# Quartered row reloads, tables loaded ahead of waits, weights one product later, and scores asked for one head ahead

**Profile.** How to read it: one execution, slowest core, us unless ns; L and a number is a source line. 1 busy time by engine, 2 the same in 40 slices (tenths; PEclk the granted TensorE clock), 3 DMA queues, 4 the chain that set the end, 5 groups by cost and what they waited for, 6 DMA issues and landing times.

```text
span 2694.5 us, 29914 instructions
## 1 busy us (share of the span) xinstructions
PE 1799.3 (67%) x10772; PEld 1222.2 (45%) x10772; DVE 1461.3 (54%) x4012; ACT 712.0 (26%) x1606; POOL 721.4 (27%) x650
## 2 busy tenths in 40 slices
PE   8998897469986666799776565677756433333333
PEld 6877686346753444576555443444645100000000
DVE  1047102346557757665553357776535777576764
ACT  1245301022345544521212235553212101010100
POOL 0000000223223223332222222333313444344441
PEclk9999898789998888899888787777978566655556
DMA  4420245879998767899989899889999999999997
GB/s 164 141 94 1 94 165 180 320 286 390 420 422 335 294 220 309 360 420 420 421 354 381 288 421 367 335 348 366 417 338 421 421 420 421 393 396 420 421 422 297
DMA packets 133890, 882.74 MB, mean 328 GB/s; under 512 B 15728, under 2 KB 22256, under 8 KB 31344
## 3 DMA queue, kind: packets, MB, share of 16 engines
q0 software_dynamic: 92880, 673.75, 61.8%
q1 hardware_dynamic: 24448, 171.37, 16.6%
q10 hardware_dynamic: 16416, 35.72, 4.0%
HBM read 860.80 MB, written 19.98 MB: 327 GB/s over the span
## 4 chain that ended last, share of the span: by engine, by line
PE 37%; DMA 37%; DVE 13%; issue 6%; ACT 5%; POOL 2%; ACTq 0%; SPq 0%; DVEq 0%; POOLq 0%
DMA uv<-in_exp_uv,idx 19%; PE psum L575 17%; PE psum L851 7%; DMA kT<-in_exp_uv,idx 7%; PE psum L871 5%; DMA xs<-hx 4%; DVE uv L1500 4%; PE psum L589 3%; DMA srch<-scs 3%; DMA v<-in_exp_uv,idx 2%; DMA scs<-work 1%; ACT L1152 1%; POOL uv L549 1%; DMA w<-in_wts 1%; ACT L889 1%
## 5 line engine op out<-in xcount | busy, mean ns | idle before, releaser
L549 POOL DMA_INDIRECT uv<-in_exp_uv,idx x492 | 555.0, 1128 | 1598.9 <-PE psum L851 973.7
L1500 DVE CUSTOM_DVE_ANT_0 uv<-uv,xs 128x1024 f32<-128x1024 f32 x492 | 594.9, 1222 | 340.3 <-DMA uv<-in_exp_uv,idx 284.6
L851 PE MATMUL psum<-uv,wst 128*32 128x512 f32 x1968 | 434.5, 834 | 395.9 <-DVE wst L1482 368.6
L575 PE MATMUL psum<-xn,w 128*128 128x256 f32 (+1 forms) x3072 | 598.2, 355 | 28.5 <-DMA w<-in_wts 15.1
L575 PEld LDWEIGHTS psum<-xn,w 128*128 128x128 f32 x3072 | 520.4, 197 | 129.4 <-issue 53.8
L851 PEld LDWEIGHTS psum<-uv,wst 128*32 128x32 f32 x1968 | 76.8, 134 | 567.3 <-DVE wst L1482 415.5
L851 PE MATMUL psum<-v,wst 128*32 128x512 f32 x288 | 200.8, 887 | 98.1 <-DVE wst L1482 98.0
L1152 ACT ACTIVATE small<-small 128x4 f32<-128x4 f32 x160 | 32.8, 205 | 778.9 <-DVE small L1500 777.8
L889 ACT ACT_TABLE_LOAD x78 | 100.1, 1283 | 400.0 <-DVE srch L1440 244.4
L851 PE MATMUL psum<-kT,wst 128*32 128x512 f32 x140 | 114.7, 970 | 39.3 <-DVE uv L1489 31.5
L1500 DVE CUSTOM_DVE_ANT_0 v<-v,xs 128x1024 f32<-128x1024 f32 x72 | 87.6, 1220 | 73.7 <-DMA v<-in_exp_uv,idx 36.4
(11 more groups left out here) (183 smaller groups left out, 2500.2 us busy)
## 6 DMA issues: line engine op xcount, KB each, us to landing
w<-in_wts SPq DMA_DIRECT2D x144, 1024.0 KB, 9.3
xs<-hx ACTq DMA_DIRECT2D x20, 512.0 KB, 13.2
w<-in_caches SPq DMA_DIRECT2D x8, 1024.0 KB, 9.7
uv<-in_exp_uv,idx POOLq DMA_INDIRECT x492, 17.7
srch<-scs ACTq DMA_DIRECT2D x40, 128.0 KB, 7.6
scs<-work ACTq DMA_DIRECT2D x16, 256.0 KB, 8.5
u<-in_keys SPq DMA_DIRECT2D x3, 1024.0 KB, 9.1
hx<-y ACTq DMA_DIRECT2D x5, 512.0 KB, 7.6
```

Source lines behind the costliest of these rows:

```text
L549: nc.gpsimd.indirect_dma_start(out=uv[SLOT[m]], out_offset=None, in_=exp_uv, in_offset=bass.IndirectOffsetOnAxis(ap=idx[k % IDX_RING][:, 4 ...
L575: last = nc.tensor.matmul(bank(n)[:, part * T:(part + 1) * T], wslot[position(n) % W_RING][:, k, part * P:(part + 1) * P], rows_of[:, k, : ...
L851: last = nc.tensor.matmul(psum[32 * j:32 * j + 32, s, :], wst[k % 2][:, j, :], uv[SLOT[item_of(4 * k + j)]][:, D + s * 512:D + (s + 1) * 512],
L1500: nc.vector.tensor_tensor_reduce(row, row, xs[:, j, :], 1.0, 0.0, ALU.mult, ALU.add, a_dot[k % 2][:, j:j + 1]).then_inc(dots, 1)
```

**Old kernel.**

- time, median of 3: 2696.63 us (2691.56 to 2697.8)
- the profiled execution: 2696.58 us, its span 2694.5 us
- busy: TensorE, VectorE: 1799.3 us (67%), 1461.3 us (54%)
- busy: ScalarE, GpSimd: 712.0 us (26%), 721.4 us (27%)
- DMA: 882.74 MB, mean 328 GB/s
- the chain that ended last: TensorE 37%, DMA 37%, VectorE 13%, issue 6%
- table loads on ScalarE, lines 889 and 1152: 78 and 94, 1283 ns each
- granted clock, mean: 0.803 of full

**Reference program.**

```python
def one(xt):                                      # 128 tokens, normalised rows
    q = (xt @ w_pq).reshape(PEER_BLOCK, PEER_HEADS, 2, D_KEY_HALF)
    s = jnp.einsum('thpd,hpkd->thpk', q, sub_keys).astype(jnp.float32)
    ts, ti = lax.top_k(s, PEER_TOPK)              # 8 heads, 2 halves, top 16 of 128
    cand_s = (ts[:, :, 0, :, None] + ts[:, :, 1, None, :]).reshape(PEER_BLOCK, PEER_HEADS, PEER_TOPK * PEER_TOPK)
    cand_i = (ti[:, :, 0, :, None] * N_KEYS + ti[:, :, 1, None, :]).reshape(PEER_BLOCK, PEER_HEADS, PEER_TOPK * PEER_TOPK)
    best_s, best_j = lax.top_k(cand_s, PEER_TOPK) # 16 of 256
    idx = jnp.take_along_axis(cand_i, best_j, axis=-1)
    g = jax.nn.softmax(best_s, axis=-1)
    u = expert_u[idx]
    act = jax.nn.gelu(jnp.einsum('thkd,td->thk', u, xt).astype(jnp.float32))
    w = (g * act).astype(xt.dtype)
    return jnp.einsum('thk,thkd->td', w, expert_v[idx])
```

**Change tried.** Loads of scores (piece 0 of a search) leave the count of pieces and may run up to two heads ahead of the search; a head counts as known one `pay` after it was scored. The reload of a tile's rows is cut into quarters with a semaphore each, and a quarter may be asked once the last product that reads it is done, from item 124 + j of the tile before. ScalarE's functions load their table before the wait instead of after it. VectorE makes the weights of four items after the next item's product instead of before it. `HOLD`, the credit taken away at a tile's start, goes from 5 to 3. The `exp_and_log()` call is moved ahead of the waits in the same way in `root` and in both attention parts, and the other `own_table` calls get their sets' full names; of these repeats one is shown.

```diff
@@ -140,17 +140,20 @@
     def __init__(self, gather, search):
         self.gather, self.search = gather, search
         self.i, self.due, self.held = 0, 0.0, 0
-        self.scored, self.route, self.piece = 0, 0, 0
+        self.scored, self.known, self.asked, self.route, self.piece = 0, 0, 0, 0, 1
 
     def go_on(self):
         pieces = 0
         while True:
-            if self.route < self.scored and pieces < 2 and self.i >= TOPK * (self.route - 2) + 3 * self.piece - 3:
+            if self.asked < min(self.known, self.route + 2):
+                self.search(self.asked, 0)
+                self.asked += 1
+            elif self.route < self.asked and pieces < 2 and self.i >= TOPK * (self.route - 2) + 3 * self.piece - 3:
                 self.search(self.route, self.piece)
                 self.piece += 1
                 pieces += 1
                 if self.piece == PIECES:
-                    self.route, self.piece = self.route + 1, 0
+                    self.route, self.piece = self.route + 1, 1
             elif self.i < min(int(self.due), TOPK * self.route):
                 if self.i == PER_TILE * (self.held + 1):
                     self.held += 1
@@ -164,6 +167,7 @@
     def pay(self, cost):
         self.due += cost * GATHERS_PER_US
         self.go_on()
+        self.known = self.scored
         self.due = min(self.due, self.i + 4.0)
 
     def close(self):
@@ -174,7 +178,7 @@
 
 
 GATHERS_PER_US = 0.40
-HOLD = 5
+HOLD = 3
 COST_GLU = (7, 7, 5)
 COST_CONV = (5, 5, 4)
 COST_ATTEND = (5, 6, 6)
@@ -442,7 +446,8 @@
     spread_ps = psum[:, 7, 0:32].rearrange("p (j k c) -> p j k c", j=4, k=2)
 
     keys_in, gffn_in, head_ready = sem("keys_in"), sem("gffn_in"), sem("head_ready")
-    consts_in, hist_in, xT_in, x_in, xs_in = [sem(n) for n in ("consts_in", "hist_in", "xT_in", "x_in", "xs_in")]
+    consts_in, hist_in, xT_in, x_in = [sem(n) for n in ("consts_in", "hist_in", "xT_in", "x_in")]
+    xs_in = [sem(f"xs_in{j}") for j in range(4)]
     sc_stored, sc_landed = [[sem(f"{n}{s}") for s in range(2)] for n in ("sc_stored", "sc_landed")]
     w_landed = [sem(f"w_landed{s}") for s in range(W_RING)]
     uv_landed = [sem(f"uv_landed{s}") for s in range(SLOTS)]
@@ -889,7 +894,9 @@
                 nc.scalar.preload_act_table_set(table[0])
 
         def own_table(name):
-            table[0] = name
+            if table[0] != name:
+                table[0] = name
+                nc.scalar.preload_act_table_set(name)
 
         def square(s, src, n):
             if s >= 2:
@@ -926,10 +933,10 @@
         def glu_out(g, j):
             n = block_number(g, GLU + j)
             T = T_OF[g]
+            own_table("sigmoid_and_others")
             act.wait_ge(blk_ps, n + 1)
             if j >= 2:
                 act.wait_ge(blk_dve, emptied(n - 2))
-            own_table("sigmoid")
             nc.scalar.activation(sq[j % 2][:, 0:T], bank(n)[:, T:2 * T], ACT.Sigmoid).then_inc(gate_ready, 1)
 
         @front.part
@@ -1105,6 +1112,7 @@
                 for c in range(2):
                     last = nc.scalar.activation(xn[g][:, 4 * c:4 * c + 4, t * P:(t + 1) * P], psum[:, 5 + c, :].rearrange("p (c t) -> p c t", c=4), ACT.Copy)
                 last.then_inc(x2T_done, 1)
+                stored[0] += 1
 
         @front.part
         def query_out(g, h):
@@ -1137,25 +1145,36 @@
                     act.wait_ge(best_ready, n - 1)
                 act.dma_start(sc[n % 2].rearrange("p m k -> p (m k)"), scs[h, :, tile, :]).then_inc(sc_landed[n % 2], 16)
             elif piece == 3:
+                exp_and_log()
                 act.wait_ge(best_ready, n + 1)
-                exp_and_log()
                 nc.scalar.activation(ex, bs, ACT.Exp, bias=nb, accum_out=esum).then_inc(exp_ready, 1)
+
+        stored, loaded = [0], [0]
+
+        def reload(pieces):
+
+            while loaded[0] < pieces:
+                tile, j = divmod(loaded[0], 4)
+                act.wait_ge(hx_stored[tile], 32)
+                if tile >= 1:
+                    act.wait_ge(dots, PER_TILE * (tile - 1) + H_AT + j + 1)
+                for a in range(4):
+                    act.dma_start(xs[32 * a:32 * a + 32, j, :], hx[tile * P + 32 * j:tile * P + 32 * j + 32, D:2 * D]).then_inc(xs_in[j], 16)
+                loaded[0] += 1
 
         def gather(i):
             tile, q = divmod(i, PER_TILE)
             if i % 4 == 0 and i > 0:
                 k = i // 4 - 1
+                own_table("gelu_apprx_tanh_and_others")
                 act.wait_ge(dots, 4 * k + 4)
                 if k >= 2:
                     act.wait_ge(diag_ready, k - 1)
-                own_table("gelu")
                 nc.scalar.activation(a_act[k % 2], a_dot[k % 2], ACT.Gelu_apprx_tanh).then_inc(acted, 1)
+            if q > H_AT and tile + 1 < stored[0]:
+                reload(4 * (tile + 1) + q - H_AT)
             if q == 0 and tile < TILES:
-                act.wait_ge(hx_stored[tile], 32)
-                if tile >= 1:
-                    act.wait_ge(dots, PER_TILE * tile)
-                for a in range(4):
-                    act.dma_start(xs[32 * a:32 * a + 32, :, :], hx[tile * P:(tile + 1) * P, D:2 * D].rearrange("(j t) n -> t j n", j=4)).then_inc(xs_in, 16)
+                reload(4 * (tile + 1))
             if (q == 7 and tile >= 1) or i == GATHERS + 1:
                 act.wait_ge(y_done, tile)
                 act.dma_start(y_s if tile == TILES else y_p[(tile - 1) * P:tile * P, :], uv[SLOT[h_item(tile - 1)]][:, 0:D]).then_inc(y_stored, 16)
@@ -1468,36 +1487,40 @@
                 nc.vector.tensor_copy(res[n % IDX_RING], spread_ps[:, :, 1, :]).then_inc(sp_done, 1)
                 nc.vector.tensor_copy(idx[n % IDX_RING].rearrange("p (j c) -> p j c", j=4), spread_ps[:, :, 0, :]).then_inc(idx_ready, 1)
 
+        def weights(k):
+            n = k // 4
+            dve.wait_ge(acted, k + 1)
+            dve.wait_ge(sp_done, n + 1)
+            did(nc.vector.tensor_tensor(w4, a_act[k % 2], res[n % IDX_RING][:, :, k % 4], ALU.mult))
+            settled()
+            if k >= 2:
+                dve.wait_ge(v_used, k - 1)
+            nc.vector.tensor_tensor(wst[k % 2], cols[:, None, C_I32:C_I32 + 32].to_broadcast([P, 4, 32]), w4[:, :, None].to_broadcast([P, 4, 32]),
+                                    ALU.mult).then_inc(diag_ready, 1)
+
         def gather(i):
             tile, q = divmod(i, PER_TILE)
-            if i % 4 == 0 and i > 0:
-                k = i // 4 - 1
-                n = k // 4
-                dve.wait_ge(acted, k + 1)
-                dve.wait_ge(sp_done, n + 1)
-                did(nc.vector.tensor_tensor(w4, a_act[k % 2], res[n % IDX_RING][:, :, k % 4], ALU.mult))
-                settled()
-                if k >= 2:
-                    dve.wait_ge(v_used, k - 1)
-                nc.vector.tensor_tensor(wst[k % 2], cols[:, None, C_I32:C_I32 + 32].to_broadcast([P, 4, 32]), w4[:, :, None].to_broadcast([P, 4, 32]),
-                                        ALU.mult).then_inc(diag_ready, 1)
             if (q == 5 and tile >= 1) or i == GATHERS + 1:
                 m = h_item(tile - 1)
                 dve.wait_ge(v_used, 32 * tile)
                 dve.wait_ge(uv_landed[SLOT[m]], landed_in_slot(m))
                 both = uv[SLOT[m]][:, 0:D].rearrange("p (s n) -> p s n", s=2)
                 nc.vector.tensor_tensor(both, both, acc, ALU.add).then_inc(y_done, 1)
+            if i == GATHERS:
+                weights(GATHERS // 4 - 1)
             if i >= GATHERS:
                 return
-            if q == 0:
-                dve.wait_ge(xs_in, 64 * (tile + 1))
             k, j = divmod(i, 4)
+            if q < 4:
+                dve.wait_ge(xs_in[j], 64 * (tile + 1))
             if k >= 2 and j == 0:
                 dve.wait_ge(acted, k - 1)
             m = item_of(i)
             dve.wait_ge(uv_landed[SLOT[m]], landed_in_slot(m))
             row = uv[SLOT[m]][:, 0:D]
             nc.vector.tensor_tensor_reduce(row, row, xs[:, j, :], 1.0, 0.0, ALU.mult, ALU.add, a_dot[k % 2][:, j:j + 1]).then_inc(dots, 1)
+            if j == 0 and k >= 1:
+                weights(k - 1)
 
         walk(front, gather, search)
 
```

More of the change, by code:

```diff
@@ L1070, in lnsq @@
             for j in range(DT):
+                own_table("silu_and_others")
                 act.wait_ge(y_norm, DT * g + j + 1)
-                own_table("silu")
                 nc.scalar.activation(y[g][:, j, :], y[g][:, j, :], ACT.Silu, bias=col(C_BCLN + j), scale=col(C_GCLN + j)).then_inc(y_ready, 1)
```

**Estimate beforehand.** Transfers were taken to bound the kernel from about 1,050 us on. Searches 35 and 10 us, reload 15, tables and weights 15 make 75, less 18 of losses: 57 us gained, 2,640 us forecast, range 2,595 to 2,685 us.

**After the run.** New time over old: 0.9763, so faster.

| | before | after |
|---|---|---|
| time, median | 2697.22 us (2691.56 to 2698.26, 4 runs) | 2631.36 us (2629.03 to 2636.95, 4 runs) |
| span of the profiled execution | 2694.5 us | 2626.6 us |
| busy: TensorE, VectorE | 1799.3, 1461.3 us | 1794.8, 1459.4 us |
| table loads on ScalarE, all lines, 1283 ns each | 202 | 203 |
| DMA | 882.74 MB, 328 GB/s | 882.75 MB, 336 GB/s |

The ratio of the times is 0.9763, 95% interval 0.9742 to 0.9784: 65.9 us less. The engines do the same work and the transfers carry the same bytes; what went away is waiting.

The account below looks back on a forecast made before the run.

Parts of the forecast that it names:

- waits inside one fixed interleaving become time at the end: Encoder, searches and gathers: gathers issued beside the encoder hardly change, so time gained early should reach the end; no separate size.
- the searches: VectorE's waits for scores from DRAM: loads asked a head earlier give 35 us before 700 us and 10 us later.
- the reload: Waits for normalised rows: quarters asked earlier give 15 us; two waits made 46.8 us, and part of each stays.
- tables and weights: VectorE's waits for the gelu: early tables and one product between give 15 us in all, for stretches before 1,050 us.
- losses that did not show: Four times as many reload transfers and buffers released one product later: 15 to 20 us lost, 18 in the sum.
- 35 us before 700 us: Searches of the first group: score loads asked a head earlier give this back; one load on the chain took 8.35 us.
- gathers go on filling free buffers during the wait: Reload waits: gathers still fill free buffers meanwhile, so the reload was counted at 15 us.
- where transfers bind: From about 1,050 us on: hiding the gelu wait by early tables and later weights buys nothing there.
- the rival that ended near 2,715 us: Gather loop: buffers released 1.2 us later stretch it, recovered waits reappear as waits for gathered rows; slower had 7% chance.

**Why the prediction was right.**

**The main cause.** The time went because waits were taken out of one fixed interleaving of all engines, and the reload of the normalised rows is the largest single part of the 65.9 us. With it whole and asked at the tile's first gather again, and all else changed, the kernel took 2656.9 instead of 2631.4 us: 25.5 us. Loading ScalarE's tables behind the waits again costs 17.8 us, making the weights before the next product 15.7 us, and loading the scores at their own search 12.2 us. The shorter hold, `HOLD` at 3 in place of 5, is worth nothing (2628.2 us with 5). Tables and weights serve the same wait, for the gelu, and if they add, which no run shows, they make 33.5 us and more than the reload. The four sum to 71.2 us, where the whole change gave 65.9 (by ratios 76 and 64 us); so they overlap a little, and nothing large is left to explain. Each was only undone in the changed kernel; none was run alone on the kernel before.

**The whole was right, by terms that were not.** The forecast was 2640 us with a gain of 57 us, the result 2631.4 us with 65.9. The step that waits inside one fixed interleaving become time at the end was right: the last group's rows were ready 55.4 us earlier (2030.0 to 1974.6 us) and the span ended 67.9 us earlier. The 12.5 us between the two fit the six gathers that the shorter hold moves beside the encoder: each moves 128 x 8 KB, 2.5 us at 421 GB/s (an estimate). With the old hold, which leaves these six for the end, the rows were ready another 15.7 us earlier (1958.9 us) and the time was the same. But the terms were mis-sized: the searches 33 us too high, the reload 10.5 us and tables and weights together 18.5 us too low, and 18 us were taken off for losses that did not show. These errors cancelled, so that the total came within 9 us is partly luck.

**The searches were counted too high: 45 us forecast, 12.2 us measured.** I had expected 35 us before 700 us. VectorE waited 54.7 us there in three places before (20.70, 16.02 and 18.00 us), and still waits 49.0 us after (20.79, 15.76 and 12.47 us). Those heads had only just been scored: their scores are stored to DRAM and read back, 8.03 and 8.35 us of transfers one after the other on the chain at 506 us, and the kernel lets no load be asked before its store has landed. Of the three waits before, the loads themselves were 1.97, 8.35 and 10.73 us, 21 of 54.7 us; in the first one the store was issued 15.6 us into the wait. The store ahead of the load stood in the chain of before, and I read past it. Where scores had long been stored, the ask did work: VectorE's waits after 1,050 us went from 49.2 to 16.2 us.

**The reload was counted too low: 15 us forecast, 25.5 us measured.** The 15 us were counted from two waits of 46.8 us on one kind of buffer; over all kinds there were four, of 108.7 us. And the step that failed was that gathers go on filling free buffers during the wait and so make it cheap. They did, for a while. The wait from 1,472 us lasted 36.9 us, from 1,483 us GpSimd issued nothing for 40.27 us because no buffer was released, and the transfers fell to a share of 0.39 and 147 GB/s between 1,510 and 1,530 us. At the 421 GB/s of gathers alone, that window lost 20 x (1 - 147/421) = 13 us of transfer (an estimate). In the changed kernel the same place has no hole (1.01 to 1.02, 319 and 376 GB/s). The wait of 36.3 us at 1,959 us left no such hole (0.92 and 368 GB/s behind it); in it TensorE did nothing for the 20 us from 1,980 us, and what it cost is not shown apart. The remaining windows of the wait moved only 305 to 376 GB/s at a full share in both kernels, so part of the reload's price probably stays (an inference).

**How the quarters work.** With the quarters kept but all asked at the tile's first gather, the kernel took 2642.8 us: 14.1 us under the whole reload and 11.4 us over the changed kernel. So asking early and landing in pieces pay about alike (by ratios 10.5 and 16.2 us; the difference between the two halves is within the intervals). In pieces, VectorE's waits sum to 101.4 us against 108.4 us for the whole reload and yet cost less. The longest is 17.4 us against 37.1 us, and a product, a piece of search or an encoder step runs between two of them; that this is why they cost less was argued and not tried by itself. That the sum of the waits is not the measure was seen again with the old hold: there the waits for these rows sum to 13.8 us in place of 57.0 us, and the kernel took as long. Quarters were also not the loss I had set against them: whatever the sixteen transfers of 128 KB per tile in place of four of 512 KB cost is inside a net gain of 14.1 us. The Trainium skill ("DMA: Bandwidth & Descriptors", section "Measured (HBM→SBUF, 128 partitions, SWDGE, issued from GpSimd)") advises batching transfers to 1 MiB or more, to reach 75% of the peak rate. Here four times smaller ones came out 14.1 us ahead. This does not test that advice, which rests on transfers issued from GpSimd while these are ScalarE's, and the pieces got semaphores of their own together with their size.

**Tables and weights were counted too low: 15 us for both, 17.8 and 15.7 us measured one by one.** The step that failed was to give them nothing after 1,050 us, "where transfers bind". I had read 96% busy between 1,050 and 1,400 us as a bound for everything after it. It was not: between 1,617 and 1,850 us, where the transfers were 89% busy at 352 GB/s, the chain of before ran through VectorE's products (16.9 and 4.1%), the table load in front of gelu (7.7%) and the attention's own VectorE work, and through no gather. In the same steps of the kernel after, between 1,580 and 1,813 us, the gathers stand ahead of VectorE's products on the chain, and the transfers are 98% busy at 396 GB/s. In places the load only moved: a table load in front of gelu still lies on the chain at 7.5%, 1.28 us nearly each time. The Trainium skill ("ScalarE: Activation LUTs", section "What ACT_TABLE_LOAD costs") gives 1283 ns for the load. The rows repeat it to the digit. The Trainium skill adds, in the same section, a drain of about 1380 ns to every switch. None shows in this case where ScalarE switches without waiting: it ends a copy at 1649.04 us, loads the table from 1649.06 us for 1.28 us and starts the gelu at 1650.36 us, with 0.02 us on either side of the load, and before all 94 loads in front of gelu it sat idle for 1.7 us together. The measurement decides: a switch cost 1.3 us here.

**The losses I subtracted were not there.** I had taken off 18 us for smaller transfers and for buffers released one product later. Weights made later gained 15.7 us, net of whatever the later release cost, and the wait for gathered rows on the main buffers did rise, from 284.6 to 381.8 us, as the rival that ended near 2,715 us had it: buffers released later, and the recovered waits back as waits for gathered rows. But the longer wait cost no time: with the weights made before the next product again it was 343.3 us, and the kernel 15.7 us slower. That VectorE arrives earlier at transfers that run closer to their full rate, and does not wait for transfers that start later, is how I read it; the mean rate went from 328 to 336 GB/s.

**What to carry to other kernels.**

A transfer share of 96% in one stretch does not make the transfers the bound of the next ones: look at what the chain runs through in that stretch, and at 20 us windows behind each long wait, where a hole can show. Price a wait by its longest unbroken piece against what the free buffers can cover, not by its total; cutting one load into pieces with their own semaphores can pay although the total wait stays. And before counting a gain for asking a load earlier, check what it must come after: a load behind a store that has just been issued can't move.

**What had not been expected of the hardware.**

The share of busy time of the transfers can be full while they carry a quarter to a third less. With the reload of rows from DRAM among the gathers, the windows had a share of 1.02 at 305, 313 and 287 GB/s (from 1,490 and 2,340 us before, from 2,275 us after), against 420 to 421 GB/s with gathers alone at the same share. Two of these windows, first of before, then of after:

```profile
2340.00:2360.00 20.00, 3.64 (x16) 0.59 (x16) 3.13 (x14) 0.21 (x1) 4.29 (x5) 0.59 1.02 313
```
```profile
2275.00:2295.00 20.00, 3.40 (x16) 0.60 (x16) 8.56 (x28) 0.20 (x1) 5.46 (x6) 0.59 1.02 287
```

Which part of the mix causes this was not tried.

One of the four 512 KB transfers of a reload took up to 37.7 us to land, with a median of 13.2 us. The 128 KB pieces still took up to 29.8 us, median 11.1 us, and up to 37.6 us, median 10.3 us, where all sixteen were asked at once. So a quarter of the bytes per transfer hardly shortened the landing of the slowest one.
